# Gathers of cached rows paced by the weight units, copies between DRAM buffers moved, and the square root's table loaded earlier, in a decoder step on eight cores

## The chip, the cores and the metric

The kernel runs on the 8 cores of one Trainium2 chip, cores 0 to 3 on one die and 4 to 7 on the other. Every core runs the same program on its own share of the rows, with no transfer between cores. The metric is device time in microseconds (us) of the slowest core, lower is better.

## The reference

One layer of a hybrid decoder, on a prompt of 512 tokens and on 8 sample sequences that each add one token to a past of 2048:

```python
h = x @ w_in + b_in      # -> u, z_pool, q, 6 x k/v, gates, z_nsa, merge gates
a = (pool_mix(u) * silu(z_pool)) @ w_up_pool
kc, vc = compress(k_cmp), compress(v_cmp)    # blocks of 32 rows, two-layer map
o = g0 * attend(q, kc, vc) + g1 * attend(q, best 16 blocks of 64 rows) + g2 * attend(q, window 512)
b = (o * silu(z_nsa)) @ w_up_nsa
y = layer_norm(ALPHA * x + (sig(g_A) * a + sig(g_B) * b) @ w_out)   # mean, variance, sqrt
```

For the samples, the keys and values of the past lie in four paged caches (`cmp_k`, `cmp_v`, `slc_k`, `slc_v`), reached through a page table of 16 pages per sequence. The outputs are y, the new key and value rows, the pooling rows, and the updated window and state buffers (the old ones shifted by a row).

## The kernel before

Each core computes 64 prompt rows with a halo of 15, one sample sequence, and the keys and values of all 512 prompt tokens. The weights, some 110 MB, stream through SBUF once, in 115 units of mostly 1 MB (`ORDER`: 12 `kv` units, then or between them `q`, `gn`, `u`, `zp`, `zn`, `ga`, `gb`, `a`, `b`, `out`, `fin`, with `w1` and `pw` for the compression and the pooling maps). SP issues the loads in this order into a ring of 5, later up to 9 slots (`RAW`); a load waits until the unit that held its slot is used. ACT rounds each unit to its high part (`split_hi`, L772), VectorE (DVE) subtracts to get the low part (`split_lo`, L926), two or three units ahead, and TensorE (PE) makes three products of each pair (L487 to L489 for `kv`, L502 to L504 for the others). The last matmul of every unit raises the semaphore `unit_used`; `used(engine, u)` waits until unit u is done. All other work hangs on units: the tables `side` say at which unit each engine does which stage. `after(u, n)` is the unit n places behind u, `late(n)` the one n places behind the first unit after `kv` 11, `ga` 3.

GpSimd (POOL) has a queue written out by hand. After the constants it does, in this order:

- `cmp_pages(0)`: 16 gathers, each 128 rows of 1 KB of the cache `cmp_k` (L408), into the tile `ct`, read by PE at unit `w1` 0 (`hidden`, L542);
- the copies of the window caches and of the state from DRAM to DRAM (`wink`, `winv`, 511 KB each, and `st`, L430 and L431);
- `store(t)` for the first four `kv` units, each behind the unit's evacuation;
- after unit `w1` 1, `cmp_pages(1)`: 16 gathers of `cmp_v` into the same tile, read at unit `w1` 2; then `store(4)` to `store(7)`;
- the store of `uT`, on whose end `pool_sums(0)` of DVE waits at unit `zn` 2 (L990), the mask, `store(8)` to `store(11)`;
- 16 gathers of `slc_k` into `kT`, read by `sample_scores(0)` at `late(17)` (L671), and the loads of the window keys and values `wkT` and `wvS` (L446, L447);
- `affine_select`, then 8 and 8 gathers of `slc_v` into `vS`, behind the scores that read `kT` in the same place; PE reads them in `sample_values(1)` (L706) at `late(31)`, the unit `a` 2;
- gain, shift and the residual rows, and two additions of the layer norm.

At the end DVE computes mean and variance, ACT the square root (L911), DVE its reciprocal (L1291), and DVE, ACT and POOL scale the rows.

Of the kernel before, what the change touches and what calls it, by code (L numbers as in the profile page):

```python
# [20 lines left out]
ACT = mybir.ActivationFunctionType  # L21
# [14 lines left out]
PAGE, NPG = 128, 16  # L36
# [59 lines left out]
ORDER = unit_order()  # L96
# [59 lines left out]
def build():  # L156
# [24 lines left out]
    with ExitStack() as ctx:  # L181
# [3 lines left out]
        def sb(name, shape, dt=F32):  # L185
            return ctx.enter_context(nc.sbuf_tensor(name, shape, dt))

        def overlay(*specs):

            with ExitStack() as part:  # L190
                return [part.enter_context(nc.sbuf_tensor(n, s, dt)) for n, s, dt in specs]
# [3 lines left out]
        kT, wkT, wvS, vnat, S8_all, pTs, qs, oT, ident_r, raw5, hi3 = overlay(  # L195
            ("kT", [P, NPG, NKV, PAGE], F32), ("wkT", [P, NKV, 512], F32), ("wvS", [P, WT, NKV * HD], F32),
            ("vnat", [P, 4, 4, HD], F32), ("S8_all", [P, 2564], F32), ("pTs", [P, (NPG + WT) * 8], F32), ("qs", [P, NH, OWN], F32),
            ("oT", [P, NH, NR], F32), ("ident_r", [P, P], F32R), ("raw5", [P, XUNIT], F32), ("hi3", [P, UNIT], F32R))
        vS, _, raw5_r = overlay(("vS", [P, NPG, NKV * HD], F32),
                                ("to_raw5", [P, 2 * 1024 + 4 * 4 * HD + 2564 + (NPG + WT) * 8 + NH * OWN + NH * NR + P], F32),  # L200
                                ("raw5_r", [P, XUNIT], F32R))
# [10 lines left out]
        ct = sb("ct", [P, GROUPS, CB, QB])  # L212
# [18 lines left out]
        pages, pagef, idx = sb("pages_sb", [P, NPG], I32), sb("pagef", [P, NPG]), sb("idx", [P, NPG], I32)  # L231
# [4 lines left out]
        stat = sb("stat", [P, 64])  # L236
# [29 lines left out]
        cmp_in, slck_in, slcv_in, win_in, norm_in = map(sem, ("cmp_in", "slck_in", "slcv_in", "win_in", "norm_in"))  # L266
# [29 lines left out]
        def after(u, n):  # L296

            return ORDER[SLOT[u] + n]

        def late(n):  # L300

            return ORDER[POST + n]
# [13 lines left out]
        def used(eng, u):  # L316

            eng.wait_ge(unit_used, SLOT[u] + 1)

        def chunk_posted(eng, kind, c):  # L320

            eng.wait_ge(posted, CHUNK_NO[(kind, c)] + 1)
# [34 lines left out]
        def split_at(n):  # L357
            return SPLIT[split_upto(n - 1) if n >= 0 else 0:split_upto(n)]
# [37 lines left out]
        @block.gpsimd  # L396
        def _(pool):
            pool.dma_start(cst[:, :], const_d).then_inc(const_in, 16)
            pool.dma_start(bias[:, :], bias_d).then_inc(const_in, 16)
            pool.dma_start(pages[:, :], page_d.to_broadcast([P, NPG])).then_inc(page_in, 16)  # L400
            pool.dma_start(w2[:, :, :].rearrange("p n e -> p (n e)"), w2_d).then_inc(const_in, 16)
            pool.dma_start(pscale[:, :], pscale_d).then_inc(const_in, 16)
            pool.dma_start(state[:, :, :].rearrange("p c j -> p (c j)"), state_d).then_inc(const_in, 16)
            pool.dma_start(b_gn[:, :], b_gn_d).then_inc(const_in, 16)

            def gather(n, dst, signal, pages=range(NPG)):
                for g in pages:
                    pool.indirect_dma_start(dst(g), None, cache_d[n], bass.IndirectOffsetOnAxis(ap=idx[:, g:g + 1], axis=0)  # L408
                                            ).then_inc(signal, 16)

            def cmp_pages(n):
                pool.dma_start(ct[:, GROUPS - 1, :, :].rearrange("p j n -> p (j n)"), pe_d[n]).then_inc(cmp_in, 16)
                gather(n, lambda g: ct[:, 2 * g:2 * g + 2, :, :].rearrange("p h j n -> p (h j n)"), cmp_in)

            def store(t):

                orig, place = KV_ORDER[t], KV_PLACE.get(t)
                signal = v_stored if t in LATE_VALUES else out_done
                pool.wait_ge(kv_a, t + 1)
                pool.wait_ge(kv_b, t + 1)  # L420
                if place is None:
                    pool.dma_start(kv_d[:, orig, :], cown[:, KV_CMP[t], :]).then_inc(signal, 16)
                else:
                    pool.dma_start(kv_d[:, orig, 0:OWN], kvT[:, place, 0:OWN]).then_inc(signal, 16)  # L424
                    pool.dma_start(kv_d[:, orig, OWN:OWN + 2], kvT[:, place, SEQ:XA]).then_inc(signal, 16)

            pool.wait_ge(idx_ready, 1)
            cmp_pages(0)
            for src, dst in ((win_k_d, wink_o), (win_vn_d, winv_o)):
                pool.dma_start(dst, src[1:512, :]).then_inc(out_done, 16)  # L430
            pool.dma_start(st_o, state_n_d[1:HALO, :]).then_inc(out_done, 16)  # L431
            for t in range(4):
                store(t)
            used(pool, ("w1", 1))
            cmp_pages(1)
            for t in range(4, 8):
                store(t)
            chunk_posted(pool, "u", 1)
            pool.dma_start(u_d, uT[:, :, HALO:NX]).then_inc(u_out, 16)
            used(pool, ("w1", 3))  # L440
            pool.dma_start(mask[:, :], kpos_d.to_broadcast([P, SEQ])).then_inc(mask_in, 16)
            for t in range(8, 12):
                store(t)

            gather(2, lambda g: kT[:, g, :, :].rearrange("p h t -> p (h t)"), slck_in)
            pool.dma_start(wkT[:, :, :].rearrange("p h t -> p (h t)"), win_kT_d).then_inc(win_in, 16)  # L446
            pool.dma_start(wvS[:, :, :].rearrange("p w c -> p (w c)"), win_v_d).then_inc(win_in, 16)  # L447

            pool.wait_ge(tie_ready, 1)
            pool.affine_select(out=tie, in_=tie, compare_op=ALU.is_gt, fill=0.0, base=0,  # L450
                               pattern=[[1, NSEL], [-1, NSEL]], channel_multiplier=0).then_inc(tie_cut, 1)
            for half in range(2):
                pool.wait_ge(ss_ready, 1 + 2 * half)
                gather(3, lambda g: vS[:, g, :], slcv_in, range(half * NPG // 2, (half + 1) * NPG // 2))

            pool.wait_ge(so_kept, 1)
            for n, dst in enumerate((gain_b, shift_b)):
                pool.dma_start(dst[0:NR, :], ln_d[n:n + 1, :].to_broadcast([NR, D])).then_inc(norm_in, 16)
            pool.dma_start(xnat[0:NR, :], x_nat_d).then_inc(norm_in, 16)

            pool.wait_ge(norm_in, 48)
            for c in range(2):
                rows = xnat[0:NR, c * CHUNK:(c + 1) * CHUNK]
                pool.wait_ge(scaled, c + 1)
                pool.tensor_tensor(rows, rows, shift_b[0:NR, c * CHUNK:(c + 1) * CHUNK], ALU.add).then_inc(y_first, 1)  # L465
            pool.wait_ge(out_done, 16 * (3 + 4 + 8))
            pool.wait_ge(u_out, 16)
            pool.wait_ge(v_stored, 16 * 8)
# [293 lines left out]
        def _(act):  # L762
# [27 lines left out]
            def keep_chunk(u):  # L790

                m = CHUNK_NO[(u[0], u[1] // PARTS[u[0]])]
                n, width = (NX if u[0] == "u" else NR), (GATES if u[0] == "gn" else CHUNK)
                used(act, u)
                if m >= 2:
                    act.wait_ge(turned, m - 1)
                act.activation(nat[0:n, m % 2, 0:width], pb[BANK[m]][0:n, 0:width], ACT.Copy).then_inc(nat_done, 1)
# [101 lines left out]
            for n, u in enumerate(ORDER):  # L899
                for stage in side.get(u, ()):  # L900
                    stage()
                for v in split_at(n):
                    split_hi(v)
                for stage in behind.get(u, ()):
                    stage()
                if u[0] == "kv":
                    keep_kv(u[1])
                if u in TURNED:
                    keep_chunk(u)
            act.wait_ge(var_ready, 1)  # L910
            act.activation(lnv[:, 2:3], lnv[:, 2:3], ACT.Sqrt).then_inc(std_ready, 1)  # L911
            act.wait_ge(ln_ready, 1)
# [7 lines left out]
        def _(dve):  # L920
# [123 lines left out]

            def identity():
                used(dve, ("kv", 11))
                dve.memset(oT[:, :, 0:1], 0.0)
                dve.tensor_copy(ident_r[:, :], ident).then_inc(mask_ready, 1)

# [359 lines left out]
```

## Time and profile before

| | |
|---|---|
| median of 3 runs | 557.67 us (557.41 to 558.34) |
| the profiled execution, its own time | 554.58 us |
| its span, slowest core (3) | 553.0 us |
| spans of cores 0 to 7 | 540.3, 551.4, 541.1, 553.0, 533.0, 544.4, 540.8, 530.5 us |
| PE, DVE, ACT, POOL busy on core 3 | 497.9, 333.3, 263.7, 121.5 us |
| moved by the DMA engines of core 3 | 138.27 MB |

A span runs from a core's first to its last instruction, and the time of the kernel is that of the slowest core with what lies around it. A share of busy time is a mean over stages: which engine or transfer is waited for changes from stage to stage. Names such as `raw<-units` are written tile and source.

### The profile page before, as it was taken

The page shows a single profiled execution, that of the slowest core. Times are in us where ns is not written, and L with a number is a line of the kernel's source. Part 1 is how long each engine was busy: PE and PEld are TensorE (multiplying, and loading weights), DVE is VectorE, ACT ScalarE, POOL GpSimd, SP SyncE. Part 2 cuts the span into 40 slices and gives each one's busy share as a digit, 9 for nine tenths or more (in the row PEclk, how much of TensorE's full clock was granted, in tenths as well). Part 3 has the DMA queues.
Part 4 walks back from the last instruction along what each step waited for, and adds up shares of the span by engine and source line. Part 5 has one row for each costly group of instructions (what it writes and reads, how often), then busy time and mean ns, then how long its engine had stood idle before and what let it go on. Part 6 is the DMA issues. An engine that isn't in the chain of part 4 may idle for free.

```text
span 553.0 us, 7930 instructions; the slowest of 8 cores (530.5 to 553.0 us)
## 1 busy us (share of the span) xinstructions
PE 497.9 (90%) x3036; PEld 366.8 (66%) x3036; DVE 333.3 (60%) x345; ACT 263.7 (48%) x221; POOL 121.5 (22%) x110
## 2 busy tenths in 40 slices
PE   0799898999299999999999998999999999999980
PEld 0695778888186978989689755664656456555570
DVE  1675524251355474556635777688698748697983
ACT  3544424150244363232622766476357557576721
POOL 2028700028300001001000786004663001000002
PEclk9999897999699999999999999899999999999995
DMA  7988958585486494776735799985699959999901
GB/s 226 326 294 223 358 164 271 159 301 186 142 288 197 191 336 129 241 253 226 255 131 228 240 323 338 341 288 223 221 282 323 380 207 263 352 334 344 373 7 39
DMA packets 22508, 138.27 MB, mean 250 GB/s; under 512 B 3822, under 2 KB 3966, under 8 KB 7394
## 3 DMA queue, kind: packets, MB, share of 16 engines
q1 hardware_dynamic: 17592, 124.09, 66.0%
q0 software_dynamic: 4880, 13.69, 8.6%
q8 instruction: 24, 0.39, 0.3%
q14 instruction: 12, 0.10, 0.1%
HBM read 136.56 MB, written 2.31 MB: 251 GB/s over the span
## 4 chain that ended last, share of the span: by engine, by line
PE 66%; DMA 16%; issue 5%; another core or an unknown queue 4%; DVE 3%; ACT 3%; DVEq 1%; SPq 0%; ACTq 0%
DMA raw<-units 15%; PE bank L502 11%; PE bank L504 10%; PE bank L503 10%; PE bank L487 7%; PE bank L488 6%; PE bank L489 6%; PE bank L542 3%; ACT hi L772 2%; PE bank L645 2%; DVE raw_r L926 1%; PE bank L671 1%; PE bank L706 1%; DMA raw<-x_all 1%
## 5 line engine op out<-in xcount | busy, mean ns | idle before, releaser
L926 DVE TENSOR_TENSOR raw_r<-raw,hi 128x2048 fp32r<-128x2048 f32 (+1 forms) x110 | 247.2, 2255 | 100.0 <-ACT hi L772 96.6
L772 ACT ACTIVATE hi<-raw 128x2048 fp32r<-128x2048 f32 (+1 forms) x110 | 206.6, 1885 | 123.5 <-DMA raw<-units 93.1
L487 PE MATMUL bank<-xall,hi 128*128 128x256 f32 (+1 forms) x384 | 111.4, 290 | 20.8 <-DVE raw_r L926 18.9
L502 PE MATMUL bank<-hi,xo 128*66 128x512 f32 (+2 forms) x272 | 105.9, 391 | 8.0 <-DVE raw_r L926 5.3
L488 PE MATMUL bank<-xall,hi 128*128 128x256 f32 (+1 forms) x384 | 110.5, 288 | 0.0
L489 PE MATMUL bank<-xall,raw_r 128*128 128x256 f32 (+1 forms) x384 | 110.5, 288 | 0.0
L504 PE MATMUL bank<-raw_r,xo 128*66 128x512 f32 (+2 forms) x272 | 104.2, 385 | 1.7 <-issue 1.7
L503 PE MATMUL bank<-hi,xo 128*66 128x512 f32 (+2 forms) x272 | 104.2, 385 | 1.0 <-issue 1.0
L487 PEld LDWEIGHTS bank<-xall,hi 128*128 128x128 f32 x384 | 75.0, 195 | 22.0 <-issue 21.4
L488 PEld LDWEIGHTS bank<-xall,hi 128*128 128x128 f32 x384 | 75.2, 196 | 0.2
L489 PEld LDWEIGHTS bank<-xall,raw_r 128*128 128x128 f32 x384 | 74.7, 195 | 0.0
L502 PEld LDWEIGHTS bank<-hi,xo 128*66 128x66 f32 (+1 forms) x272 | 38.0, 140 | 33.4 <-issue 12.9
L504 PEld LDWEIGHTS bank<-raw_r,xo 128*66 128x66 f32 (+1 forms) x272 | 37.8, 139 | 26.7 <-issue 3.3
L503 PEld LDWEIGHTS bank<-hi,xo 128*66 128x66 f32 (+1 forms) x272 | 38.0, 140 | 22.5 <-issue 1.7
L787 ACT ACTIVATE kvT<-bank,bias_sb 128x256 f32<-128x256 f32 x8 | 3.8, 475 | 74.3 <-PE bank L489 53.0
L938 DVE TENSOR_SCALAR kvT<-bank,bias_sb 128x258 f32<-128x258 f32 x8 | 3.9, 486 | 52.8 <-PE bank L489 34.0
L424 POOL DMA_DIRECT2D kv<-kvT x8 | 4.4, 546 | 114.7 <-DVE kvT L938 114.6
L408 POOL DMA_INDIRECT kT<-slc_k,idx x16 | 27.8, 1736 | 4.3 <-issue 4.3
L408 POOL DMA_INDIRECT vS<-slc_v,idx x16 | 24.9, 1558 | 11.0 <-PE bank L671 7.0
L408 POOL DMA_INDIRECT ct<-cmp_k,idx x16 | 21.7, 1358 | 4.3 <-issue 4.3
L465 POOL TENSOR_TENSOR xnat<-xnat,shift_b 66x512 f32<-66x512 f32 x2 | 3.1, 1556 | 83.5 <-ACT xnat L916 83.5
L502 PE MATMUL bank<-hi,mo 128*66 128x512 f32 x48 | 19.0, 395 | 0.8 <-DVE raw_r L926 0.8
(254 smaller groups left out, 570.6 us busy)
## 6 DMA issues: line engine op xcount, KB each, us to landing
raw<-units SPq DMA_DIRECT2D x112, 1024.0 KB, 18.1
raw<-x_all SPq DMA_DIRECT2D x4, 1028.0 KB
raw<-units SPq DMA_DIRECT2D x2, 512.0 KB, 14.3
raw<-x_own SPq DMA_DIRECT2D x1, 640.0 KB
gain_b<-ln POOLq DMA_DIRECT2D x1, 528.0 KB, 7.4
shift_b<-ln POOLq DMA_DIRECT2D x1, 528.0 KB, 12.7
xnat<-x_nat POOLq DMA_DIRECT2D x1, 528.0 KB, 18.0
y<-xnat SPq DMA_DIRECT2D x4, 130.0 KB
```

The lines of the kernel that those rows point to most:

```text
L408: pool.indirect_dma_start(dst(g), None, cache_d[n], bass.IndirectOffsetOnAxis(ap=idx[:, g:g + 1], axis=0)).then_inc(signal, 16)
L487: pe.matmul(out, wh, xall[:, 0, k, cols], start=(k == 0), stop=False)
L488: pe.matmul(out, wh, xall[:, 1, k, cols], start=False, stop=False)
L489: last = pe.matmul(out, wl, xall[:, 0, k, cols], start=False, stop=(k == KD - 1))
L502: pe.matmul(out, x[:, k, 0, rows], high[:, cs], start=(k == 0), stop=False)
L503: pe.matmul(out, x[:, k, 1, rows], high[:, cs], start=False, stop=False)
L504: last = pe.matmul(out, x[:, k, 0, rows], low[:, cs], start=False, stop=(k == kt - 1))
L542: last = pe.matmul(pb[6][:, 0:GROUPS * QB], w1[:, j * P:(j + 1) * P], ct[:, :, jj, :], start=(jj == 0), stop=(jj == CB - 1))
L645: last = pe.matmul(out, vnat[:, 2 * br + h, r, :], pT[:, br, r * P:(r + 1) * P], start=False, stop=(br == 1 and r == 3))
L671: last = pe.matmul(pb[c][0:8, :], qsm[:, h, :], kT[:, 4 * c:4 * c + 4, h, :], start=(h == 0), stop=(h == 1))
L772: act.activation(h, r, ACT.Copy).then_inc(hi_done, 1)
L926: dve.tensor_tensor(lo, r, h.bitcast(F32), ALU.subtract).then_inc(lo_done, 1)
```

## The change

Three things. Each gather gets a wait of its own ahead of it, `pace(g)`, on the use of a unit. Counted in `ORDER`, the gathers of `cmp_k` wait two by two for `q` 0 to `q` 4, `kv` 2, `q` 5 and `q` 6; those of `cmp_v` one by one for the 16 units from `u` 3 to `zp` 7; those of `slc_k` for `ga` 3 to `ga` 14, one or two each; the first eight of `slc_v` for `gb` 4 to `gb` 11, the others two by two for `gb` 12 to `gb` 15. The copies from DRAM to DRAM move from behind the first set of gathers to behind `store(7)`, ahead of the store of `uT`. ACT gets a square root of one column of a scratch tile behind its last other work, so that the table load that comes ahead of the first square root comes there, and DVE a `memset` of that column.

```diff
-            def gather(n, dst, signal, pages=range(NPG)):
+            def gather(n, dst, signal, pages=range(NPG), pace=None):
                 for g in pages:
+                    if pace is not None:
+                        used(pool, pace(g))
                     pool.indirect_dma_start(dst(g), None, cache_d[n], ...)
...
-            cmp_pages(0)
+            cmp_pages(0, lambda g: ORDER[2 + g // 2])
+            for t in range(4):
+                store(t)
+            used(pool, ("w1", 1))
+            cmp_pages(1, lambda g: after(("w1", 1), 1 + g))
+            for t in range(4, 8):
+                store(t)
             for src, dst in ((win_k_d, wink_o), (win_vn_d, winv_o)):
                 pool.dma_start(dst, src[1:512, :]).then_inc(out_done, 16)
             pool.dma_start(st_o, state_n_d[1:HALO, :]).then_inc(out_done, 16)
-            for t in range(4):
-                store(t)
-            used(pool, ("w1", 1))
-            cmp_pages(1)
-            for t in range(4, 8):
-                store(t)
             chunk_posted(pool, "u", 1)
...
-            gather(2, lambda g: kT[:, g, :, :].rearrange("p h t -> p (h t)"), slck_in)
+            gather(2, lambda g: kT[:, g, :, :].rearrange("p h t -> p (h t)"), slck_in,
+                   pace=lambda g: late(3 * g // 4))
...
-                gather(3, lambda g: vS[:, g, :], slcv_in, range(half * NPG // 2, (half + 1) * NPG // 2))
+                gather(3, lambda g: vS[:, g, :], slcv_in, range(half * NPG // 2, (half + 1) * NPG // 2),
+                       pace=lambda g: late(17 + g if g < 8 else 25 + (g - 8) // 2))
...
+            act.activation(stat[:, 60:61], stat[:, 61:62], ACT.Sqrt)
             act.wait_ge(var_ready, 1)
             act.activation(lnv[:, 2:3], lnv[:, 2:3], ACT.Sqrt).then_inc(std_ready, 1)
...
                 used(dve, ("kv", 11))
+                dve.memset(stat[:, 61:62], 0.0)
                 dve.memset(oT[:, :, 0:1], 0.0)
```

## Rows read from the trace of the kernel before

**Rows 1.** The page of core 3: span, chain that ended last, bandwidth in 40 slices.

```profile
span 553.0 us, 7930 instructions; the slowest of 8 cores (530.5 to 553.0 us)
...
GB/s 226 326 294 223 358 164 271 159 301 186 142 288 197 191 336 129 241 253 226 255 131 228 240 323 338 341 288 223 221 282 323 380 207 263 352 334 344 373 7 39
...
PE 66%; DMA 16%; issue 5%; another core or an unknown queue 4%; DVE 3%; ACT 3%; DVEq 1%; SPq 0%; ACTq 0%
```

**Rows 2.** Spans of single cores: span, mean granted TensorE clock.

```profile
core 1: 551.4 us, clock 0.969
...
core 3: 553.0 us, clock 0.966
...
core 5: 544.4 us, clock 0.977
```

**Rows 3.** Waits of core 3: waiting engine and line, releaser, us, times, longest.

```profile
ACT kvT L787 <- remote: 21.3, 1, 21.3
```

**Rows 4.** Products of `kv` 4 and `kv` 5: core 3, core 1, core 5.

```profile
L489 PE MATMUL bank<-xall,raw_r x64: 277/282/289, 122.1 to 168.9; 128*128 128x256 f32 x32, 128*128 128x258 f32 x32
...
L489 PE MATMUL bank<-xall,raw_r x64: 277/282/289, 120.5 to 164.5; 128*128 128x256 f32 x32, 128*128 128x258 f32 x32
...
L489 PE MATMUL bank<-xall,raw_r x64: 277/282/289, 122.0 to 157.1; 128*128 128x256 f32 x32, 128*128 128x258 f32 x32
```

**Rows 5.** POOL's queue on core 3: start us, duration us, line, operation.

```profile
38.29 2.51 POOL L408 DMA_INDIRECT ct<-cmp_k,idx  x1 [0.27 <-issue]
...
64.06 0.56 POOL L430 DMA_DIRECT2D wink<-win_k_rows  x1
...
120.66 1.00 POOL L408 DMA_INDIRECT ct<-cmp_v,idx  x1 [0.27 <-issue]
...
141.48 0.95 POOL L408 DMA_INDIRECT ct<-cmp_v,idx  x1 [0.27 <-issue]
...
216.82 0.91 POOL L439 DMA_DIRECT2D u<-uT  x1
...
308.55 1.00 POOL L408 DMA_INDIRECT kT<-slc_k,idx  x1 [0.27 <-issue]
...
339.42 0.95 POOL L408 DMA_INDIRECT kT<-slc_k,idx  x1 [0.27 <-issue]
```

**Rows 6.** Core 5, ACT and then PE, in order of time around 320 us.

```profile
316.21 1.91 ACT L772 ACTIVATE hi<-raw 128x2048 fp32r<-128x2048 f32 x1 [2.54 <-DMA raw<-units]
...
321.50 0.67 PE L527 MATMUL bank<-cst,nat 66*128 66x66 f32 x4 [4.85 <-ACT nat L797]
```

**Rows 7.** Gathers of `slc_k` and of the last 8 pages of `slc_v`, core 5.

```profile
L408 POOL DMA_INDIRECT kT<-slc_k,idx x16: 946/1081/2964, 297.1 to 324.2; - x16
...
DMA to landing us min/median/max: 8.0/8.9/10.9
...
L408 POOL DMA_INDIRECT vS<-slc_v,idx x8: 946/951/2589, 394.1 to 405.7; - x8
...
DMA to landing us min/median/max: 4.5/6.1/9.2
```

**Rows 8.** The chain that ended last on core 3, in order of time: start us, us, what.

```profile
74.27 8.22 DMA raw<-units
...
234.79 4.45 PE bank L542 x32
...
380.46 3.53 PE bank L671 x8
...
430.90 0.53 PE bank L698 x2
...
440.15 7.00 PE bank L706 x32
```

**Rows 9.** DVE on core 3: the wait for `uT`, and the end.

```profile
226.80 0.28 DVE L990 TENSOR_SCALAR uT<-uT,cst 128x120 f32<-128x120 f32 x1 [4.61 <-DMA u<-uT]
...
540.03 0.16 DVE L1291 RECIPROCAL hid<-hid 66x1 f32<-66x1 f32 x1 [1.02 <-ACT hid L911]
```

**Rows 10.** ACT on core 3 at the end.

```profile
538.43 1.28 ACT L911 ACT_TABLE_LOAD   x1 [9.61 <-DVE hid L1283]
```

More of the change, by code:

```diff
@@ L404, in _, with cmp_pages @@
             pool.dma_start(b_gn[:, :], b_gn_d).then_inc(const_in, 16)
-            def gather(n, dst, signal, pages=range(NPG)):
+            def gather(n, dst, signal, pages=range(NPG), pace=None):
                 for g in pages:
+                    if pace is not None:
+                        used(pool, pace(g))
                     pool.indirect_dma_start(dst(g), None, cache_d[n], bass.IndirectOffsetOnAxis(ap=idx[:, g:g + 1], axis=0)
                                             ).then_inc(signal, 16)
-            def cmp_pages(n):
+            def cmp_pages(n, pace):
                 pool.dma_start(ct[:, GROUPS - 1, :, :].rearrange("p j n -> p (j n)"), pe_d[n]).then_inc(cmp_in, 16)
-                gather(n, lambda g: ct[:, 2 * g:2 * g + 2, :, :].rearrange("p h j n -> p (h j n)"), cmp_in)
+                gather(n, lambda g: ct[:, 2 * g:2 * g + 2, :, :].rearrange("p h j n -> p (h j n)"), cmp_in, pace=pace)
             def store(t):
```

## The prediction

> **What bounds the kernel now.** I read the page, the cores, the waits, then single engines in order of time. The chain that ended last is two thirds PE, 16% DMA, and 4% something the profile can't name [rows 1]. So most of the span is PE's own work, the same on all cores, and what tells the cores apart is how long PE stands. The spans differ by 22.5 us [rows 1]; cores 3 and 1 end at 553.0 and 551.4, core 5 at 544.4 [rows 2]. The metric is the slowest core, so what counts is first what sets 3 and 1 back, and then how far down core 5 lets the time go.
>
> The unnamed part is one event. On core 3 ACT waits 21.3 us for `kv` 4 to be evacuated, released by nothing the profile knows [rows 3]. PE's products of `kv` 4 and `kv` 5 run from 122.1 to 168.9 there, 46.8 us, on core 1 44.0, on core 5 35.1 [rows 4]. The work between is the same. Core 3 loses 11.7 us to core 5 in this stretch, core 1 8.9. The wait lies in the burst of `cmp_v` gathers, one every 1.2 to 2.6 us from 120.66 to 141.48 [rows 5]. In the waits of all cores, cores 0 to 3 have this releaser in this stretch and 4 to 7 do not, though they gather too.
>
> The second place is the `ga` stage: `slc_k` is gathered from 308.55 to 339.42 [rows 5] while the DMA engines move 323 and 338 GB/s (slices 24 and 25 of 40, [rows 1]). ACT, in order, waits 2.54 us for a late unit, then does its exponentials and the evacuation for which PE waits 4.85 us on core 5 [rows 6].
>
> **The change part by part.**
>
> *`cmp_v`, one gather per unit.* Removes the burst; the 16 gathers spread over the 16 units from `u` 3 to `zp` 7. They are needed at 234.79, where the second compression starts [rows 8]; between the last one's unit, `zp` 7, and that point PE has two `kv` units and three products, one product less than the 35.1 us of [rows 4], so about 32 us, of which issue and landing take at most 2.9 and 10.9 [rows 7]. Some 18 us remain. What they give back is unknown between 0 (the stall has another cause) and all of it, 11.7 on core 3 and 8.9 on core 1 [rows 4]. I take all of it, since place and duration of the stall are those of the burst. Behind the gathers in POOL's queue stand `store(4)` to `store(7)`, outputs for which nobody waits, and the last of which goes at 216 with either order.
>
> *`slc_k`.* Before, about 12 gathers are issued by the time ACT gets its unit at 316.21 on core 5 (27.1 us for 16, [rows 7]); at 8.9 us each to land, some 6 of them are in by then. Paced by `ga` 3 to `ga` 7, four land by then. Two gathers of 128 KB less at about 330 GB/s are 0.8 us, which ACT and then PE get back on every core that waits there. Bounds: 0, and the whole 4.85 us [rows 6]. I take 0.8, because the bytes are what a landing consists of in a saturated stretch. The last gather now waits for `ga` 14, five units and their side work ahead of its reader at 380.46; two units with theirs take 9.25 us around `a` 0 (430.90 to 440.15, [rows 8]), so that is some 20 us against 2.9 + 10.9. The window loads come behind it instead of at 341, six units ahead of their reader. Covered.
>
> *`slc_v`.* This is the tightest wait. The last two gathers wait for `gb` 15, which ends at 430.90; PE reads `vS` at 440.15 [rows 8], 9.25 us later. The first of the two issues at once, the second 1.2 us on, and lands after 6.1 us (median): 7.3, so 2 us to spare. With the slowest issue (2.59 + 0.27) and the slowest landing (9.2) [rows 7] it is 12.1, PE waits 2.9 us. I take 0; bounds 0 to 2.9 on all cores.
>
> *`cmp_k` and the copies.* Gathers start 7 us later, at the end of `q` 0, and the last six now start when `kv` 2 ends, together with the load of `kv` 3, which takes 8.22 us from its issue at 74.27 and is on the chain [rows 8]. Six gathers are 0.79 MB, 2.4 us at 330 GB/s. In exchange the copies, 1 MB read and 1 MB written from 64.06 [rows 5], are gone from just before it, and the gathers ahead of `kv` 2 are one or two fewer (0.4 to 0.8 us). I take 0, bounds a gain of 2 and a loss of 2.4.
>
> *The copies at their new place.* Three issues of 0.5 us stand ahead of the store of `uT`, at 216.82 before, and its data queue behind 1 MB. DVE already waits 4.61 us for it, until 226.80 [rows 5, 9]; now until 228.4 to 234 (1.6 us of issue, up to 5 of transfer). DVE's next unit, `zn` 3, is needed by PE behind `w1` 2, which starts at 234.79 and takes 4.45 [rows 8], at 239.2: 1.8 us of sums and 2.3 us of subtraction behind 228.4 end at 232.5, behind 234 at 238.1. PE's work on `kv` 8 and `w1` 2 hides it. I take 0; without that cover it would cost 1.6 to 7.
>
> *The table.* It takes 1.28 us behind the variance [rows 10]; DVE idles 1.02 us for the root [rows 9], and the rest is hidden by DVE's first centring. Moved ahead, into 9.61 us in which ACT idles [rows 10], it gives 1.0 on all cores. Bounds 0.9 and 1.3. The Trainium skill (ScalarE: Activation LUTs, What ACT_TABLE_LOAD costs) puts a switch of tables at 1.28 us and a drain of 1.38 more; by that the gain would be up to 2.4. The trace has the 1.28, and no drain between it and the root.
>
> *The waits themselves and the `memset`*: POOL's next gather starts 0.27 us behind the one before [rows 5], the `memset` is one instruction of one column. Nothing.
>
> **Sum.** Core 3: 553.0 - 11.7 - 0.8 - 1.0 = 539.5. Core 1: 551.4 - 8.9 - 0.8 - 1.0 = 540.7. Core 5: 544.4 - 0.8 - 1.0 = 542.6, now the slowest. The profiled execution took 554.58, 1.58 over its span, so 544.2, which is 10.4 less. Its own time is 3.1 below the median of the runs shown; from 557.67 the same step leads to **547.3**.
>
> **The rivals.**
>
> 1. *The stall isn't the burst's doing.* It comes whatever the pace, only on cores 0 to 3, for a reason the profile doesn't name. For it: the cores of the other die gather at the same pace and lose nothing. Against: it begins and ends with the gathers. Then 0.8 + 1.0 remain, 555.9; with the `slc_k` part at nothing, 556.7. The Trainium skill (DMA: Bandwidth & Descriptors, SWDGE vs HWDGE vs iDMA) says that each DMA engine takes its internal queues in turns, the software one and the hardware one among them. By that rule a burst can't crowd out the weight loads, pacing gives no bytes back, and the time would be that of this rival, with the `slc_k` part at nothing. A 4.85 us wait behind late units in the `slc_k` stretch [rows 6] speaks against it as far as it goes.
>
> 2. *`slc_v` comes late.* The stall of `cmp_v` goes, and PE waits for `vS` ahead of L706 instead: 547.3 + 2.9 = 550.2. Margin and prices above.
>
> 3. *The slower one: each gather holds PE a little.* Now every gather starts at the moment a unit's completion is signalled, when SP issues a load too. If on cores 0 to 3 it is such a coincidence that holds signals, 64 of them take the place of one burst. Core 3 has 553.0 - 539.5 = 13.5 us to lose, so it decides from 0.21 us a gather; at 0.3 us it is 19.2, the time 557.67 + 5.7 = 563.4. For it: 11.7 us over the 16 gathers of the burst are 0.73 each. Against: the `slc_k` burst [rows 5] has no such wait on core 3.
>
> That the waits don't bind can be left out: at each set POOL reaches the first gather no later than the named unit ends.
>
> **How the numbers follow.** Forecast (all of it, or nearly) 0.52, its own range 543 to 551; rival 1 0.24; rival 2 0.10; rival 3, with its kin of late units, 0.12; something between forecast and no change 0.02. Runs of this kernel lie within 0.17%, so 0.2% (1.1 us) is about what can be told from no change. Rival 1 lies 1.0 to 1.8 below the median and is in part within that: same 0.09, faster 0.79, slower 0.12. The range goes up to 558, over rivals 1 and 2, and down to 542 for a `slc_k` gain of up to 4.85 and 1 or 2 from `kv` 2 on core 5; it leaves out rival 3 and about 0.04 below.
>
> **What would show it.** Right: no unnamed wait at `kv` 4 on cores 0 to 3, and L489 from `kv` 4 to `kv` 5 in about 35 us on each; core 5 or another of its die among the slowest; PE's wait ahead of L527 near 320 us shorter by about 1 us; L706 with no wait for a gather; DVE idle some 2 to 7 us more at L990, with PE unmoved at `zn` 3; the reciprocal 1.0 us sooner behind the variance. Wrong: an unnamed wait of 9 us or more on cores 1 and 3, PE idle ahead of L706 or of `kv` 3, or many short waits of ACT and DVE with no known releaser.

## The result, and the profile after

The changed kernel takes 559.25 us (median of 42 runs), the kernel before, on the same chip and in turns with it, 556.33 (42 runs). The ratio is 1.0048, interval 1.0033 to 1.0062: slower by 0.5%, where 1.9% faster was forecast. The profiled execution took 557.38 us, its slowest core 555.8. In some executions of either kernel the cores of one die show a lower clock and take longer: medians here and below are over all executions, ratios over the others alone, and the two part visibly only in run 5 below, where the others have a median of 551.36 us.

The page of core 3: span, bandwidth in 40 slices, the chain that ended last (before: [rows 1]).

```profile
span 555.8 us, 7996 instructions; the slowest of 8 cores (544.6 to 555.8 us)
...
GB/s 227 311 300 223 268 259 194 310 228 227 223 320 223 291 155 193 319 215 189 155 268 187 320 337 338 313 248 234 213 317 335 186 133 254 346 335 343 359 14 38
...
PE 71%; DMA 18%; issue 3%; DVE 3%; ACT 2%; POOL 1%; DVEq 1%; SPq 1%; ACTq 0%; POOLq 0%
```

The 4% of "another core or an unknown queue" are gone. Four cores end within 1.4 us of each other, spans and clocks (before: [rows 2]):

```profile
core 0: 554.4 us, clock 0.969
...
core 3: 555.8 us, clock 0.969
...
core 5: 554.8 us, clock 0.971
...
core 7: 554.7 us, clock 0.967
```

The products of `kv` 4 and `kv` 5 on cores 3, 1 and 5 (before: [rows 4]; L489 is now L493):

```profile
L493 PE MATMUL bank<-xall,raw_r x64: 277/282/289, 115.1 to 149.3; 128*128 128x256 f32 x32, 128*128 128x258 f32 x32
...
L493 PE MATMUL bank<-xall,raw_r x64: 277/282/289, 114.9 to 149.2; 128*128 128x256 f32 x32, 128*128 128x258 f32 x32
...
L493 PE MATMUL bank<-xall,raw_r x64: 277/282/289, 115.4 to 149.7; 128*128 128x256 f32 x32, 128*128 128x258 f32 x32
```

They take 34.2 us on core 3 where they took 46.8, and 34.3 on the others. They also start 7.0, 5.6 and 6.6 us sooner. No core has an unnamed wait left.

What took this back comes later. POOL's queue on core 3 from 406 us (start, duration, line, operation, idle time before and its releaser), the gathers of `slc_v`:

```profile
405.97 1.86 POOL L410 DMA_INDIRECT vS<-slc_v,idx  x1 [1.83 <-PE bank L508]
408.75 8.28 POOL L410 DMA_INDIRECT vS<-slc_v,idx  x1 [0.93 <-PE bank L508]
417.30 6.72 POOL L410 DMA_INDIRECT vS<-slc_v,idx  x1 [0.27 <-issue]
424.29 0.96 POOL L410 DMA_INDIRECT vS<-slc_v,idx  x1 [0.27 <-issue]
...
432.28 0.95 POOL L410 DMA_INDIRECT vS<-slc_v,idx  x1 [0.27 <-issue]
```

DVE in the same stretch:

```profile
409.19 4.47 DVE L931 TENSOR_TENSOR raw_r<-raw,hi 128x2048 fp32r<-128x2048 f32 x2
413.59 0.41 DVE L1246 TENSOR_TENSOR gb<-bank,bias_sb 128x264 f32<-128x264 f32 x1
413.93 2.27 DVE L931 TENSOR_TENSOR raw_r<-raw,hi 128x2048 fp32r<-128x2048 f32 x1
416.13 0.30 DVE L1181 COPY pTs<-bank 128x160 f32<-128x160 f32 x1
...
416.52 6.67 DVE L931 TENSOR_TENSOR raw_r<-raw,hi 128x2048 fp32r<-128x2048 f32 x3
424.71 0.43 DVE L1246 TENSOR_TENSOR gb<-bank,bias_sb 128x264 f32<-128x264 f32 x1 [1.51 <-PE bank L531]
```

The first long gather ends at 417.03, 0.83 us behind the subtraction that ends at 416.20 and is followed by copies out of `bank`. The second lies under the three subtractions (6.72 and 6.67 us) and ends 0.8 us behind them. And PE, for the last gather, which lands at 438.5:

```profile
438.67 1.86 PE L710 MATMUL bank<-vS,pTs 128*8 128x256 f32 x4 [11.28 <-DMA vS<-slc_v,idx]
```

The second place is the copies. POOL, core 3 (before: [rows 5]):

```profile
197.26 0.54 POOL L438 DMA_DIRECT2D wink<-win_k_rows  x1
197.79 0.51 POOL L438 DMA_DIRECT2D winv<-win_v_rows  x1
198.29 0.49 POOL L439 DMA_DIRECT2D st<-state_rows  x1
198.77 0.95 POOL L441 DMA_DIRECT2D u<-uT  x1
```

Then DVE for `uT` (before: [rows 9]), its last sum and the subtraction of `zn` 3 behind it, ACT for the weights of `zn` 3, and PE for that unit, each from its engine's timeline:

```profile
220.05 0.28 DVE L995 TENSOR_SCALAR uT<-uT,cst 128x120 f32<-128x120 f32 x1 [17.41 <-DMA u<-uT]
...
221.68 0.16 DVE L1017 SCALAR_TENSOR_TENSOR mp<-stat,uT 128x2 f32<-128x2 f32 x1
221.79 2.29 DVE L931 TENSOR_TENSOR raw_r<-raw,hi 128x2048 fp32r<-128x2048 f32 x1
...
219.51 1.91 ACT L776 ACTIVATE hi<-raw 128x2048 fp32r<-128x2048 f32 x1 [19.29 <-DMA raw<-units]
...
224.23 0.66 PE L506 MATMUL bank<-hi,xo 128*66 128x512 f32 x1 [4.54 <-DVE raw_r L931]
...
232.75 0.44 PE L531 MATMUL bank<-cst,nat 66*128 66x66 f32 x4 [1.31 <-ACT nat L801]
```

PE waits for a subtraction that itself waits for two things, and both come late together: ACT has rounded the weights of `zn` 3 at 221.42, and DVE is done with the sums behind `uT` at 221.84. Either alone would have held PE, to within 0.5 us on every core. `uT` took 21.2 us to land (9.9 before), the copies 13.8 and 15.6, against 6.7 and 7.3 at their old place.

The `ga` stage on core 5, ACT and then PE (before: [rows 6]):

```profile
315.70 1.91 ACT L776 ACTIVATE hi<-raw 128x2048 fp32r<-128x2048 f32 x1 [3.23 <-DMA raw<-units]
...
320.99 0.67 PE L531 MATMUL bank<-cst,nat 66*128 66x66 f32 x4 [4.29 <-ACT nat L801]
```

And the end on core 3, where the reciprocal no longer waits (before: [rows 9]):

```profile
542.10 0.15 DVE L1289 TENSOR_SCALAR hid<-hid 66x1 f32<-66x1 f32 x1
542.17 0.74 DVE L1294 SCALAR_TENSOR_TENSOR xnat<-xnat,hid,gain_b 66x512 f32<-66x512 f32 x1
542.83 0.15 DVE L1297 RECIPROCAL hid<-hid 66x1 f32<-66x1 f32 x1
```

**Core 3 in three stretches.** The last product of `kv` 11 starts at 293.9 rather than 305.7, 11.8 us gained: `kv` 4 starts 7.0 us sooner, `kv` 4 and 5 are 12.6 us shorter, and 7.8 are lost again behind them, where PE stands 5.85 us at `zn` 3. The first product with `vS` starts at 438.67 rather than 440.15 [rows 8], so that between the two 10.3 us are lost, 11.28 of them the wait. From there to the end it is 117.1 us rather than 112.9. Of the 4.3 more, 1.9 are the clock at L710 (granted 0.70 of full speed from 438.6 to 445, a mean of its two levels of 1.2 and 2.4 GHz, after PE had stood for 11.28 us; in the kernel before it was 1.00, the higher level, for the same products). PE's waits in this stretch come to 4.3 us rather than 2.1, one of them 3.48 at `b` 5. The table gives back 1.1. What is left, some 1.3, goes with the granted clock of 0.81 to 0.85 behind that wait, from 480 to 490, where it was 1.00 before. -11.8 + 10.3 + 4.3 = +2.8, the difference of the spans.

### The profile page after: what moved, and what is told of

Read it like the earlier page. It is cut to its first block, busy times and chain, and to the rows that moved or that the text cites. A ratio compares the mean times of both kernels' runs of the same rounds, so it can differ in the third digit from the quotient of the medians.

```text
span 555.8 us, 7996 instructions; the slowest of 8 cores (544.6 to 555.8 us)
## 1 busy us (share of the span) xinstructions
PE 498.0 (90%) x3036; PEld 365.9 (66%) x3036; DVE 333.4 (60%) x346; ACT 264.6 (48%) x222; POOL 140.2 (25%) x110
## 4 chain that ended last, share of the span: by engine, by line
PE 71%; DMA 18%; issue 3%; DVE 3%; ACT 2%; POOL 1%; DVEq 1%; SPq 1%; ACTq 0%; POOLq 0%
DMA raw<-units 13%; PE bank L506 11%; PE bank L507 11%; PE bank L508 11%; PE bank L491 8%; PE bank L493 8%; PE bank L492 8%; DMA raw<-x_all 4%; PE bank L546 2%; PE bank L710 2%; PE bank L649 1%; POOL vS L410 1%; PE bank L675 1%; DMA vS<-slc_v,idx 1%; PE bank L531 1%
## 5 line engine op out<-in xcount | busy, mean ns | idle before, releaser
L493 PE MATMUL bank<-xall,raw_r 128*128 128x256 f32 (+1 forms) x384 | 109.8, 286 | 0.0
L493 PEld LDWEIGHTS bank<-xall,raw_r 128*128 128x128 f32 x384 | 74.1, 193 | 0.0
L410 POOL DMA_INDIRECT vS<-slc_v,idx x16 | 36.6, 2288 | 24.6 <-PE bank L508 22.4
L410 POOL DMA_INDIRECT ct<-cmp_v,idx x16 | 24.6, 1540 | 47.4 <-PE bank L493 30.1
L410 POOL DMA_INDIRECT kT<-slc_k,idx x16 | 25.1, 1570 | 28.2 <-PE bank L508 26.1
L410 POOL DMA_INDIRECT ct<-cmp_k,idx x16 | 24.6, 1540 | 18.4 <-PE bank L508 9.6
## 6 DMA issues: line engine op xcount, KB each, us to landing
raw<-units SPq DMA_DIRECT2D x2, 512.0 KB, 14.2
```

Of the source, the lines that this page charges most:

```text
L493: last = pe.matmul(out, wl, xall[:, 0, k, cols], start=False, stop=(k == KD - 1))
```

## Experiments

All ratios are against the kernel before, run in turns with it; its medians were 555.3 to 558.3 us. "Paced" means that each gather waits for a unit of its own.

### The gathers of `slc_v`

**1. The changed kernel with `slc_v` not paced.**

```diff
-  gather(3, ..., pace=lambda g: late(17 + g if g < 8 else 25 + (g - 8) // 2))
+  gather(3, ...)
```

> The changed kernel with the gathers of slc_v unpaced, as in the kernel before. In the changed kernel PE waits 11.3 us ahead of L710 for vS, and two of the gathers, issued while VectorE works without a gap, take 8.3 and 6.7 us. Theory D (a gather can't be issued while VectorE works without a gap, so the paced gathers, put into such a stretch, come late): no wait ahead of L710, gathers of 1 to 3 us, 11 us less than the changed kernel, about 548, 0.985 of the kernel before. Rival C (the copies alone make the kernel slower; the wait for vS only takes up time that would be lost behind it anyway, in the stretch bound by DMA): the wait goes, but under 3 us come back, 556 to 558, ratio 1.00.

Measured: 546.29 us, 0.985 (0.9815 to 0.9885). On core 3 the gathers take at most 2.6 us each; the last one is issued at 406.03, and the products with `vS` (now L709) follow at 429.54 with no wait:

```profile
406.03 0.95 POOL L410 DMA_INDIRECT vS<-slc_v,idx  x1 [0.27 <-issue]
...
429.54 7.07 PE L709 MATMUL bank<-vS,pTs 128*8 128x256 f32 x32
```

This one term turns the sign of the whole.

**2. The kernel before with only `slc_v` paced.**

> The kernel before with the pace of slc_v alone. Theory D, the gathers of the second half fall into DVE's stretch without a gap: two or more of them take 4 us or longer to issue, PE waits some 11 us for vS on every core, ratio 1.020 to 1.025. Rival 2 of the prediction: PE waits 2.9 us at most, ratio up to 1.005.

Measured: 570.01 us, 1.022 (1.015 to 1.0291), as the first theory has it. On core 3 the first two gathers of the second half take 8.17 us (from 420.41) and 4.52.

**3. One wait on `gb` 12 ahead of the second half, none between.**

```diff
   pool.wait_ge(ss_ready, 1 + 2 * half)
+  if half == 1:
+      used(pool, ("gb", 12))
-  gather(3, ..., pace=...)
+  gather(3, ...)
```

> The changed kernel with one single wait for gb 12 ahead of the second eight gathers of slc_v, none between them, and the first eight unpaced. Theory D: the first two of the eight take 8 and 7 us again, as the stretch of VectorE is the same, and PE waits 9 to 12 us for vS; time as the changed kernel, 557 to 559.5. Rival W (each wait on a unit, or gathers one by one, costs POOL the time): eight gathers of 1.2 to 2 us each, done by 422, landed by 428, PE waits under 1 us, 548.

Measured: 560.81 us, 1.0101 (1.0053 to 1.0149). With one wait in place of sixteen the first gathers of the second half still take 8.07, 4.52 and 2.02 us on core 3 and PE waits 11.2. It is not the number of waits that costs, but where the gathers fall.

**4. The second half two units earlier** (`23 +` for `25 +` in the pace).

> The changed kernel with the second eight gathers of slc_v paced two units earlier, by gb 10 to gb 13 instead of gb 12 to gb 15. Theory D: VectorE works without a gap from about 406.9 to 423.2 (core 3), the gathers issued before it take 1 to 3 us, those that fall into it 6 to 8 us; the last is issued near 427 and lands near 431, PE still waits 3 to 5 us for vS, 552 to 553. Rival P (the gathers only come late because their pace is late, with some 7 us from wait to landing): the last is issued at 412 and lands at 419, no wait at all and every gather under 3 us, 548.

Measured: 559.75 us, 1.0082 (1.0048 to 1.0116). The size was missed. The eighth gather of the first half still waits for `gb` 11 and stands ahead of the second half, which so starts at 411.75 on core 0, inside the stretch; its first gather takes 8.91 us, and PE waits 10.1 to 12.4 us on the eight cores. The edit had moved next to nothing.

**5. The whole of `slc_v` earlier:** two by two for `gb` 4 to `gb` 7 and `gb` 8 to `gb` 11.

```diff
-  pace=lambda g: late(17 + g if g < 8 else 25 + (g - 8) // 2)
+  pace=lambda g: late(17 + g // 2 if g < 8 else 21 + (g - 8) // 2)
```

> The changed kernel with each gather of slc_v still behind a unit of its own, but the units earlier: two by two for gb 4 to gb 7, then gb 8 to gb 11, so that the last ones start near 406 us, before DVE's stretch without a gap (407 to 423). Theory D, what costs is that gathers fall into that stretch: all 16 gathers take 0.95 to 3 us each, PE has no wait for vS, and the time is that of slc_v without waits, about 546, ratio 0.985. Rival W, waiting for units one by one costs in itself (each wake of POOL, each gather meeting a load of SP): 555 or more, ratio 1.00.

Measured: 557.62 us, ratio 0.988 (0.9827 to 0.9934). The ratio is near that without waits, though 64 waits stand in the queue, which speaks against what each wait might cost. "No wait for `vS`" was missed: on core 0, 14 gathers take 3.1 us at most, but the last two, behind `gb` 11, touch the stretch, 8.91 us from 408.76 and 6.68 from 417.97, and PE waits 3.51 (1.1 to 3.6 over the cores).

**6. Run 3 with the wait on `gb` 14.**

> The run with one wait for the second half of slc_v, now on gb 14 instead of gb 12, some 7 us later (418 rather than 411). Theory D: the gathers that would have stood still until DVE's stretch ends are issued behind it, the first takes up to 6 us and the others 1 to 3, the last is issued within 2 us of the time that it had with gb 12, ratio 1.007 to 1.014. Rival, the time of an issue has nothing to do with DVE: everything comes 7 us later, ratio 1.020 to 1.025.

Measured: 562.03 us, 1.0101 (1.0024 to 1.0179), the ratio of run 3. POOL, core 3:

```profile
417.61 5.49 POOL L410 DMA_INDIRECT vS<-slc_v,idx  x1 [31.08 <-PE bank L509]
423.37 2.03 POOL L410 DMA_INDIRECT vS<-slc_v,idx  x1 [0.27 <-issue]
...
433.77 0.95 POOL L410 DMA_INDIRECT vS<-slc_v,idx  x1 [0.27 <-issue]
```

The burst starts 6.3 us later than in run 3 (411.35) and its last gather comes 0.1 us later (433.69 there). What was issued inside the stretch had gained nothing. The first gather ends at 423.10, 0.8 us behind the second of three subtractions (417.80 to 424.57): a gather can get in between two of them.

**7. Run 3 with gaps in DVE's work.** The work is the same; two subtractions wait.

```diff
+  LEAD = {("a", 1): ("gb", 15), ("a", 2): ("a", 0)}
   for v in split_at(n):
+      if v in LEAD:
+          used(dve, LEAD[v])
       split_lo(v)
```

> The run with one wait on gb 12 for the second half of slc_v, and two waits added to DVE: the subtraction of a 1 waits for gb 15, that of a 2 for a 0. All work is the same, but DVE now stands for about 2 us near 419 and for about 4 us near 423, where it had worked without a gap. Theory D, DVE's work keeps GpSimd from issuing: the second gather of the half, 4.5 us before, is done in the first gap, and the others go in the second one, the last issue comes 3 to 5 us sooner and PE waits 6 to 8 us for vS rather than 11; ratio about 1.000 to 1.004 against the 1.010 of that run. Rival Q, the issue waits for room in the transfer queues that the weight loads fill: the gathers take as long as before, the wait stays 11 us, ratio 1.008 to 1.012.

Measured: 556.63 us, 0.9999 (0.9968 to 1.0031). DVE, core 3 (L934 is `split_lo`):

```profile
416.46 2.27 DVE L934 TENSOR_TENSOR raw_r<-raw,hi 128x2048 fp32r<-128x2048 f32 x1
...
421.06 2.33 DVE L934 TENSOR_TENSOR raw_r<-raw,hi 128x2048 fp32r<-128x2048 f32 x1 [1.94 <-PE bank L509]
427.28 4.50 DVE L934 TENSOR_TENSOR raw_r<-raw,hi 128x2048 fp32r<-128x2048 f32 x2 [3.90 <-PE bank L509]
```

POOL:

```profile
411.50 8.07 POOL L410 DMA_INDIRECT vS<-slc_v,idx  x1 [23.70 <-PE bank L509]
419.84 0.95 POOL L410 DMA_INDIRECT vS<-slc_v,idx  x1 [0.27 <-issue]
421.06 0.95 POOL L410 DMA_INDIRECT vS<-slc_v,idx  x1 [0.27 <-issue]
422.28 1.93 POOL L410 DMA_INDIRECT vS<-slc_v,idx  x1 [0.27 <-issue]
...
428.12 2.27 POOL L410 DMA_INDIRECT vS<-slc_v,idx  x1 [0.27 <-issue]
```

The second gather takes 0.95 us in the first gap, where it took 4.52 under the subtractions. The last is issued 5.6 us sooner and PE waits 6.3 us rather than 11.2 (on the other cores 7.0 to 9.6 rather than 9.8 to 11.5). The ratio fell by 0.0102, 5.7 us, more than any core's wait did; where the rest comes from is open. The third, started together with a subtraction, is not held; the fourth, started inside it, is (1.93). With the same transfers in the queues that is DVE's doing, and the rival falls.

### The copies

**8. The changed kernel with the copies back at their old place**, behind `cmp_pages(0)`. As those gathers now wait for units, the copies start at 78.8 us on core 3, not at 64.1 as in the kernel before.

> The changed kernel with the copies from DRAM to DRAM back behind the first set of gathers. In the changed kernel the load of zn 3 takes 21 us and PE stands 4.5 and 1.3 us at zn 3 to w1 3, with a lower clock behind it. Theory K (the copies, put among four weight loads, hold those up): zn 3 lands in 10 us, no wait of PE there, 6 us less than the changed kernel, about 553, ratio 0.994; and the old stall at kv 2 and kv 3 comes back in part if the copies made it (then 3 us of it are lost again, 556). Rival (loads this slow come from the store of uT with its small packets, which is there in both): no change, 559.

Measured: 555.66 us, 1.0013 (0.9979 to 1.0048). The 40 us around `zn` 3 on core 3, of the changed kernel and then of this one (stretch, length, busy time of PE, PEld, DVE, ACT, POOL, granted clock, DMA share, GB/s):

```profile
195.00:235.00 40.00, 34.15 (x212) 27.33 (x211) 16.24 (x26) 12.40 (x11) 2.99 (x5) 0.96 0.96 219
```

```profile
195.00:235.00 40.00, 39.73 (x258) 32.74 (x258) 21.42 (x39) 14.21 (x13) 3.06 (x5) 1.00 0.87 232
```

PE is busy for 5.6 us more and does 46 products more. With the copies in the stretch the DMA engines are busier (0.96 against 0.87) and move less. DVE waits 7.67 us for `uT`, not 17.41. The load of `zn` 3 lands in 14.2 us rather than 21.2, and no core waits there, so theory K has the place and its rival falls. It missed the size: 1.9 us of the 6 show in the ratio, and the interval touches that of the changed kernel. On core 3 the last product of `kv` 11 comes 5.9 us sooner (288.0), the first one with `vS` 3.5 sooner (435.2): later waits take part of it back. The copies take 13.1 and 15.0 us to land at this place, and on core 3 PE's only wait of 0.8 us or more between them and `kv` 4 is one of 1.20 us: how long a copy is under way does not tell what it costs.

**9. The kernel before with only the copies moved.**

> The kernel before with the copies alone moved behind store(7). Theory A: at the new place they set back zn 3 by 5 to 7 us on every core, at the old one they had set back kv 2 and kv 3 by 2 to 3; so zn 3 shows 5 to 7 us more and the whole is 2 to 5 us slower, ratio 1.004 to 1.009, the stall at kv 4 stays. Theory B, the copies are hidden at either place (the term 0 of the prediction): ratio 0.998 to 1.002.

Measured: 557.99 us, 1.0022 (0.999 to 1.0054), which leaves both theories in reach. Its profile shows the loss: PE stands 6.38 us ahead of L504 at `zn` 3 on core 0. Part of it is paid ahead of `kv` 4, which starts 3.8 us sooner (mean of the cores), as PE no longer waits at `kv` 3.

**10. The changed kernel with both undone** (runs 1 and 8 together).

> The changed kernel with two parts undone: the gathers of slc_v wait for no unit, and the copies stand behind the first set of gathers again; the other paces and the early table stay. Theory A, the two losses have separate places and add: slc_v paced cost about 13 us (the run without that pace gave 0.985), the copies 3.6 us (kv 11 ended that much sooner with them back), so about 542 to 543, ratio 0.977 against the kernel before, no wait ahead of zn 3 and none for vS. Theory B, the time that the copies give back at zn 3 is taken again by the later stages, whose loads are limited by the DMA engines: 545 to 546, ratio 0.983, the same as with only slc_v unpaced.

Measured: 543.14 us, 0.9707 (0.9664 to 0.9751). Theory B falls. The time is that of theory A, the ratio lies below it, as the kernel before took 558.25 us here and 555.28 beside runs 1 and 8. So the two losses at least add; by the ratios they do more than that, by the times they just about add, and this is not settled. Against run 1 (0.985) the copies' place is worth 1.4%, clear of both intervals, which run 8 alone did not show.

**11. The same with the copies at the tail.**

```diff
   pool.wait_ge(norm_in, 48)
+  used(pool, ("fin", 1))
+  for src, dst in ((win_k_d, wink_o), (win_vn_d, winv_o)):
+      pool.dma_start(dst, src[1:512, :]).then_inc(out_done, 16)
+  pool.dma_start(st_o, state_n_d[1:HALO, :]).then_inc(out_done, 16)
```

> As the run with both parts undone, but the copies are issued near the end, behind fin 1, when no weight load is left. Theory A, what the copies cost is what they take from weight loads: at the tail they cost nothing, kv 2 and kv 3 land as in the changed kernel and zn 3 as with the copies back, 0 to 2 us less than with the copies behind the first gathers, ratio 0.972 to 0.977. Rival, the end waits for the copies themselves: they took 6.7 to 15.6 us to land elsewhere, and about 10 us are left behind fin 1, so up to 5 us more than with the copies at their old place, ratio up to 0.986.

Measured: 539.19 us, 0.9655 (0.9614 to 0.9697), the lowest median of all, 3.4% under the kernel before. It beats theory A's range, though its interval overlaps that of run 10, so that the gain of the tail over the old place is likely and not shown. On core 7, the slowest (537.6 us), the copies are issued at 517.16, when no load is left. `wink` on core 0:

```profile
L464 POOL DMA_DIRECT2D wink<-win_k_rows x1: 520/520/520, 515.9 to 515.9; - x1
...
DMA to landing us min/median/max: 4.6/4.6/4.6
```

4.6 us to land, against 13.8 at the place of the change; nothing waits for it.

### The other parts, each alone in the kernel before

**12. `cmp_v` paced.**

> The kernel before with one part of the change: the gathers of cmp_v each wait for a unit. Theory A, the stall at kv 4 and kv 5 is the burst's doing: it goes on cores 0 to 3, kv 11 ends at 287 to 291 on all cores, and the slowest core gains 7 to 11 us, ratio 0.980 to 0.988. Rival 1 of the prediction, the stall stays whatever the pace: ratio 1.00 and an unnamed wait of 9 us or more on cores 1 and 3.

Measured: 548.87 us, 0.9832 (0.9795 to 0.9868). No core has the unnamed wait at `kv` 4. In the six profiles in which `cmp_v` is a burst (before, runs 2, 9, 13, 14 and 16) the cores of one die have such waits of 5.9 us or more between 128 and 150 us; in the twelve in which it is paced no core has one there.

**13. `cmp_k` paced.**

> The kernel before with the pace of cmp_k alone. The copies stand behind these gathers and so come later by some 15 us too. The prediction's term for both together: a gain of up to 2 us from kv 2 or a loss of up to 2.4 us at kv 3, 0 taken, ratio 0.996 to 1.004. Theory after the traces: the load of kv 2, which landed 3.4 us sooner in the changed kernel, does so here, and the copies at about 80 to 95 us set something behind kv 3 back by 2 to 5 us instead (u 2 came late in the run with the copies back): ratio 0.996 to 1.002.

Measured: 551.68 us, 0.9923 (0.9881 to 0.9964), better than either. It is not the pace alone: the copies behind the gathers start at 81.5 us on core 3 rather than at 64.1. And the stall of the `cmp_v` burst, still there, fell on cores 5, 6 and 7 of the other die, and on none of 0 to 3. The waits of core 5:

```profile
ACT kvT L789 <- remote: 18.2, 1, 18.2
```

**14. `slc_k` paced.**

> The kernel before with the pace of slc_k alone. The prediction's term: two gathers fewer ahead of the late unit, 0.8 us less, ratio 0.997 to 1.000. The rival after the traces: the stall near 316 us is that of the loads, whose units land late whatever the gathers do (ga 9 stayed 5 to 6 us late with the pace), so no gain, ratio 0.998 to 1.003.

Measured: 554.68 us, 0.9971 (0.9936 to 1.0007): not told from no change.

**15. Run 11 with `slc_k` not paced.**

> The run with the copies at the tail and slc_v without waits, now with the gathers of slc_k without waits too. If the pace of slc_k is worth what the run of it alone showed in its middle (0.9971), this is 1 to 2 us slower, ratio 0.966 to 0.970; if it is worth nothing, 0.9655 as before; it stays 5 us or more late at ga 9 or ga 13 either way.

Measured: 541.06 us, 0.9744 (0.9694 to 0.9794). Against run 11 this leans to a gain for the pace, 1.9 us by the times, but the two intervals touch. Nothing here shows it.

**16. The table loaded ahead.**

> The kernel before with the square root's table alone loaded ahead. The prediction's term: 1.0 us less, between the last matmul and the reciprocal, ratio 0.998. The rival, the early table load stands in ACT's way or is loaded again: no change in that distance, ratio 1.000.

Measured: 555.75 us, 0.9999 (0.9958 to 1.004), too wide for 0.2%. The profile settles it: from the start of the last step of the variance to that of the reciprocal it is 0.73 us (537.90 to 538.63, core 3), and was 1.82.

## Why the prediction was wrong

**`cmp_v`: right.** It took 11.7 us on core 3; the stretch is 12.6 shorter. Run 12 shows the part alone, and rival 1 falls: the stall is the burst's. What inside the burst holds the signals stays open. That "the cores of the other die gather at the same pace and lose nothing" did not speak for rival 1: one die has the stall in each profile with a burst, and in run 13 it was the other one.

**`slc_v`: the step that failed.** The prediction put this wait at 0, at most 2.9 us. Its margin took "the slowest issue (2.59 + 0.27)" from [rows 7], and those gathers were issued before the stretch into which the change moves them. What DVE does there stood in the trace of before, core 3:

```profile
422.14 4.48 DVE L926 TENSOR_TENSOR raw_r<-raw,hi 128x2048 fp32r<-128x2048 f32 x2
426.54 0.41 DVE L1240 TENSOR_TENSOR gb<-bank,bias_sb 128x264 f32<-128x264 f32 x1
426.89 2.27 DVE L926 TENSOR_TENSOR raw_r<-raw,hi 128x2048 fp32r<-128x2048 f32 x1
...
429.48 6.67 DVE L926 TENSOR_TENSOR raw_r<-raw,hi 128x2048 fp32r<-128x2048 f32 x3
```

No gather of the kernel before, on any core, started in a row of three subtractions, so 2.59 us was no bound. What sets the length could have been read there: 197 of its 512 gathers took over 1.3 us, and each ended 0.81 to 0.91 us behind the end of a subtraction. Rival 2 had the place and the mechanism's outline (PE waits for `vS` ahead of the values) with a price of 2.9 us; it measures 11.28 of wait and 1.9 of clock, 13.2 us on core 3, and 11 us in the ratio of run 1 against the changed kernel. As the wait falls on every core (9.9 to 12.2 us) it goes into the metric whole. The forecast was 10.4 us below, the result is 2.7 above, 13.1 in all: 11 of them are this term by run 1, and the other 2 are of the size of the copies by run 8.

**The copies: the second failed step.** Taken at 0 with "up to 5 of transfer", covered by `kv` 8 and `w1` 2. It costs PE 4.54 + 1.31 us on core 3. Two things were wrong. The store of `uT` landed 11.3 us later than before (21.2 for 9.9), not up to 5, so that the cover was too short by itself. And the prediction asked who waits for `uT`, not what becomes of the weight loads issued beside the copies: ACT waited 19.29 us for `zn` 3. With the copies away PE's waits there go (run 8).

**`cmp_k` and the copies' old place: mis-sized the other way.** Taken together at 0, between a gain of 2 and a loss of 2.4. Over the eight cores `kv` 4 starts at 120.4 us on the mean before and at 114.0 in the changed kernel; with only the copies moved (run 9) at 116.6, with only `cmp_k` paced (run 13) at 117.1. So each part gives 3 to 4 us and the two 6.4, which offsets what the copies cost at `zn` 3. That the total miss is close to the one term above rests on this offset, and is in so far luck. Without the two losses the kernel is faster than forecast: 0.9707 in run 10, where 547.3 of 557.67 is 0.981.

**`slc_k`: not shown.** PE's wait on core 5 is 4.29 us for 4.85, 0.6 less where 0.8 was forecast, but the unit is late anyway: cores 0, 3 and 7, where this wait was 0.7 us at most before, now wait 4.07, 3.10 and 3.67 for it. Run 14 leaves anything from 0 to the forecast and more. **The table: right**, 1.09 us for 1.0; the 2.4 us that go with the drain of the Trainium skill (ScalarE: Activation LUTs, What ACT_TABLE_LOAD costs) did not come, and in the changed kernel, where the load follows ACT's last other work within 0.02 us (532.48 to 532.49, core 3) and the root follows the load (533.77 to 533.79), no drain shows. **Rival 3 fell:** the changed kernel has no wait with an unknown releaser, and runs 3 and 5 speak against a price for each wait. Of its "kin of late units" one came, `zn` 3, from the copies and not from the gathers.

## What to carry to other kernels

A gather has two costs, its place in the data stream and the time in which GpSimd can issue it. Before one is moved, look at what VectorE does at the new place, and take its price from gathers under like work or call it unknown. For bulk copies for which nobody waits, ask which loads are in flight beside them, and not only where their reader is: of the three places tried, the one with no load left had the lowest time.

## What the runs showed of the hardware

How long GpSimd takes to issue an indirect gather of 128 rows hangs on VectorE's subtractions of two SBUF tiles. In the 18 profiles, over all cores, the 2,777 gathers that meet none take 0.94 to 1.29 us. Each of the 4,057 that take over 1.3 us ends 0.35 to 0.91 us behind the end of one, 3,961 of them 0.81 us or more. In the stretch from 409 to 423 us of core 3 and its like on the other cores and runs, the first gather takes 5.5 to 9.0 us. The Trainium skill (SBUF — State Buffer, Who interferes with whom and Summary: rules for kernel authors) says that a VectorE instruction with two SBUF inputs contends with a GpSimd instruction that reads SBUF, and that the second to issue waits until the first is done. The trace agrees on the pair, if the reading of the indices (`idx`) is what counts in a gather. On the length it shows more: one subtraction takes 2.29 us, and the gather from 417.30 waited through three, 6.72 us. Here the measurement decides: the wait can last over several instructions, up to the end of a gapless row, though in run 6 a gather got in ahead of the last.

In the 40 us around `zn` 3, the copies from DRAM to DRAM beside the weight loads went with a busy share of the DMA engines of 0.96 rather than 0.87 and with 219 GB/s moved rather than 232 (core 3, run 8 against the changed kernel).
